# Forming shift and scale of the first modulation on TensorE instead of VectorE

**Profiler page.** How to read it: one execution, slowest core, us unless ns; L and a number is a source line. 1 busy time by engine, 2 the same in 40 slices (tenths; PEclk the granted TensorE clock), 3 DMA queues, 4 the chain that set the end, 5 groups by cost and what they waited for, 6 DMA issues and landing times. The chain is left out here.

```text
span 768.2 us, 9787 instructions; the slowest of 8 cores (757.9 to 768.2 us)
## 1 busy us (share of the span) xinstructions
PE 671.2 (87%) x3421; PEld 497.2 (65%) x3421; DVE 492.1 (64%) x965; ACT 367.2 (48%) x631; POOL 29.9 (4%) x22
## 2 busy tenths in 40 slices
PE   0398877897997999999999998999978989899876
PEld 0277875776876887877888886788545455444432
DVE  2687766585665665545676458663898679765452
ACT  2774353623234245542214858453857666473231
POOL 0000002510000000000000221000000000000000
PEclk9977876776898899999999999999989999899989
DMA  9995644101011011011014835547683969979992
GB/s 244 344 333 173 191 151 147 55 0 56 1 55 55 1 55 56 2 56 55 9 47 107 277 137 205 181 158 260 227 296 142 301 227 319 348 256 341 335 344 84
DMA packets 22992, 127.40 MB, mean 166 GB/s; under 512 B 2944, under 2 KB 3200, under 8 KB 11424
## 3 DMA queue, kind: packets, MB, share of 16 engines
q1 hardware_dynamic: 19120, 115.56, 44.4%
q10 hardware_dynamic: 3536, 10.94, 5.0%
q0 software_dynamic: 288, 0.28, 0.1%
HBM read 123.36 MB, written 2.36 MB: 164 GB/s over the span
## 5 line engine op out<-in xcount | busy, mean ns | idle before, releaser
L1183 PE MATMUL pj<-w_hi,a_hi 128*128 128x512 f32 (+2 forms) x492 | 210.5, 428 | 8.9 <-DVE a_lo L1854 5.5
L1183 PE MATMUL pj<-w_hi,a_lo 128*128 128x512 f32 (+2 forms) x492 | 199.2, 405 | 0.0
L1183 PE MATMUL pj<-w_lo,a_hi 128*128 128x512 f32 (+2 forms) x492 | 199.0, 404 | 0.0
L902 DVE TENSOR_TENSOR w_lo<-raw,w_hi 128x1024 fp32r<-128x1024 f32 x78 | 92.8, 1226 | 48.8 <-ACT w_hi L1475 47.9
L1183 PEld LDWEIGHTS pj<-w_hi,a_hi 128*128 128x128 f32 (+1 forms) x492 | 95.5, 194 | 34.1 <-issue 10.7
L1183 PEld LDWEIGHTS pj<-w_hi,a_lo 128*128 128x128 f32 (+1 forms) x492 | 95.2, 194 | 25.1 <-issue 1.7
L1183 PEld LDWEIGHTS pj<-w_lo,a_hi 128*128 128x128 f32 (+1 forms) x492 | 95.9, 195 | 18.4 <-issue 1.2
L1475 ACT ACTIVATE w_hi<-raw 128x1024 fp32r<-128x1024 f32 x78 | 79.6, 1053 | 43.3 <-DMA raw<-in_weights 29.5
L1529 ACT ACTIVATE arena<-sc,nmax 128x512 f32<-128x512 f32 (+5 forms) x76 | 40.6, 537 | 95.3 <-DVE nmax L2032 49.2
L1430 PE MATMUL po<-arena 128*128 128x64 f32 (+2 forms) x400 | 54.4, 283 | 18.5 <-ACT arena L1619 12.5
L1430 PEld LDWEIGHTS po<-arena 128*128 128x128 f32 (+1 forms) x400 | 50.3, 196 | 23.9 <-issue 14.2
(11 more groups left out here) (270 smaller groups left out, 926.0 us busy)
## 6 DMA issues: line engine op xcount, KB each, us to landing
raw<-in_weights SPq DMA_DIRECT2D x52, 1024.0 KB, 6.4
arena<-in_weights SPq DMA_DIRECT2D x45, 1024.0 KB, 12.8
arena<-in_ada_t SPq DMA_DIRECT2D x12, 1024.0 KB, 21.7
arena<-in_x ACTq DMA_DIRECT2D x4, 512.0 KB, 13.5
arena<-in_x ACTq DMA_DIRECT2D x1, 2048.0 KB, 13.4
x_rows<-arena ACTq DMA_DIRECT2D x4, 512.0 KB, 3.7
arena<-in_mem ACTq DMA_DIRECT2D x1, 1024.0 KB, 15.8
arena<-in_b_gate ACTq DMA_DIRECT2D x6, 136.0 KB
```

Of the source, the lines that this page charges most:

```text
L902: return V.tensor_tensor(lo[:, z].rearrange("p k n -> p (k n)"), raw_ring[pl.raw_slot[u]][:, half], hi[:, z].rearrange("p k n -> p (k n)") ...
L1183: mm = pe.matmul(dst, st[x], mv[y], start=b["first"] and i == 0 and z == 0, stop=b["last"] and i == last and z == 2)
```

**Timings so far.**

- median of 3 runs (lowest, highest): 773.09 us (770.84, 775.45)
- the profiled execution, its time and the span of its slowest core: 770.18 us, 768.2 us
- TensorE busy over the span: 671.2 us (87%)
- VectorE busy, ScalarE busy: 492.1 us (64%), 367.2 us (48%)
- modulation sums on VectorE (line 1842), 24 of 1.22 us: 28.5 us
- low part of a tile of `h` on VectorE (line 1854), 128x512: 0.69 us each
- copy of silu(c) to all partitions by DMA (line 1006): 512 KB
- DMA engines busy, 20 to 60 us: 98% or more

**Computes.**

```python
mod = jax.nn.silu(c) @ w_ada[l] + b_ada[l]          # (1024,) @ (1024, 3072)
shift, scale, gate = jnp.split(mod, 3, axis=-1)
h = rmsnorm(x, g_pre[l]) * (1.0 + scale[:, None, :]) + shift[:, None, :]
proj = h @ w_in[l]
...
x = x + gate[:, None, :].astype(x.dtype) * y        # y comes much later
```

**Change tried.** The weights of shift and scale are laid out by input channel instead, so that a partition holds one input, and a chunk holds two groups of 128 inputs for 512 shift and 512 scale outputs. TensorE multiplies them by silu(c), in four column tiles of 32 that fill one PSUM bank; four chunks sum up in it, and VectorE copies it out. Four small matmuls against a column of ones at two places fold the partial sums and turn them into a column for each group of 128 outputs, and VectorE adds bias and gain as before. The first four chunks serve the first half of the channels, the next four the second half; the sums of the latter run on TensorE behind beats 0, 1, 2 and 3, and their fold behind beat 3. The bank of the sums and that of the folds are those into which the last two tiles of `x` were transposed, so these two transposes now come after the second half's shift and scale. silu is taken on the column form of `c`; the copy over all partitions is formed on TensorE and ScalarE, for gate alone. Two of the four tiles of `x` are scaled on VectorE. The order of the loads changes in places.

```diff
@@ -83,8 +83,14 @@
              tile(a["conv_w_2"].reshape(-1)), tile(a["conv_b_2"]), pair(a["moba_q_gain_2"]),
              pair(a["moba_k_gain_2"]), a["memq_gain_2"][:, None], a["memk_gain_2"][:, None],
              tile(a["ffn_conv_w_2"].reshape(-1)), tile(a["ffn_conv_b_2"]), tile(a["cmp_pe_k"].reshape(-1)),
-             tile(a["cmp_pe_v"].reshape(-1))]
+             tile(a["cmp_pe_v"].reshape(-1)), tile(a["c"][0])]
     return np.ascontiguousarray(np.concatenate(parts, axis=1))
+
+
+def ada_rows(w):
+
+    v = w[:, 0:2 * D].reshape(4, 2, P, 2, 2, 512)
+    return np.ascontiguousarray(v.transpose(4, 0, 2, 1, 3, 5).reshape(8, P, 2, 2 * 512))
 
 
 def token_positions(a):
@@ -743,6 +749,7 @@
         packed_rms = small[:, 144:145]
 
         half_ms = small[:, 146:150]
+        row_of = small[:, 150:152]
         x1o = view(40, 4)
         xo = view(44, 4)
         qT = part(16, 0, 4 * OWN_W, "p (b n) -> p b n", b=4)
@@ -814,11 +821,15 @@
         params_in = sem("params_in")
         x_in = [sem(f"x_in{j}") for j in range(NT)]
 
-        ada_chunk = [0, 1, 4, 5, 2, 3, 6, 7, 8, 9, 10, 11]
         ada_slot = [0, 1, 2, 3, 4, 5, 0, 1, 2, 3, 4, 5]
         ada_in = [sem(f"ada_in{i}") for i in range(6)]
         ada_used = sem("ada_used")
-        crow_in = sem("crow_in")
+        crow_turned = sem("crow_turned")
+        crow_ready = sem("crow_ready")
+        ada_summed = sem("ada_summed")
+        ada_folded = sem("ada_folded")
+        gate_used = sem("gate_used")
+        x_scaled = sem("x_scaled")
         grow_in = sem("grow_in")
         gmem_in = sem("gmem_in")
         high_taken = sem("high_taken")
@@ -1003,23 +1014,26 @@
             def _(sp):
 
                 sp.dma_start(first[:, 0:CST + 5 + N_COLS], t_in["first"]).then_inc(consts_in, 16)
-                sp.dma_start(crow, t_in["c"].broadcast_to([P, D])).then_inc(crow_in, 16)
-                sp.dma_start(raw[:, 0], t_in["weights"][0]).then_inc(raw_in[0], 16)
-
-                ada = t_in["ada_t"].rearrange("(c m p) k -> p c m k", m=2, p=P)
+                gate = t_in["ada_gate"].rearrange("(c m p) k -> p c m k", m=2, p=P)
+
                 def load_ada(i):
                     if i >= 6:
-                        sp.wait_ge(ada_used, ada_slot.index(ada_slot[i]) + 1)
-                    sp.dma_start(ada_t[:, ada_slot[i]], ada[:, ada_chunk[i]]).then_inc(ada_in[ada_slot[i]], 16)
-
-                for i in range(8):
+                        sp.wait_ge(ada_used, i - 5)
+                    sp.dma_start(ada_t[:, ada_slot[i]], t_in["ada_rows"][i] if i < 8 else gate[:, i - 8]
+                                 ).then_inc(ada_in[ada_slot[i]], 16)
+
+                for i in range(2):
+                    load_ada(i)
+                sp.dma_start(raw[:, 0], t_in["weights"][0]).then_inc(raw_in[0], 16)
+                for i in range(2, 6):
                     load_ada(i)
                 sp.dma_start(raw[:, 1], t_in["weights"][1]).then_inc(raw_in[1], 16)
-                load_ada(8)
+                for i in range(6, 8):
+                    load_ada(i)
                 for half in range(2):
                     wait_lo(sp, 0, half)
                 sp.dma_start(raw[:, 0], t_in["weights"][2]).then_inc(raw_in[0], 16)
-                for i in range(9, 12):
+                for i in range(8, 12):
                     load_ada(i)
                 for v, kv in enumerate("kv"):
                     sp.dma_start(w2s[:, v], t_in["cmp_w2_" + kv].rearrange("a (m p) n -> p (a m) n", p=P)
@@ -1104,13 +1118,55 @@
             @block.tensor
             def _(pe):
 
-                for n in range(2 * NT):
+                pe.wait_ge(ready_act, 1)
+                for k in range(D // P):
+                    mm = pe.matmul(sc[k // 4][:, P * (k % 4):P * (k % 4) + P],
+                                   CI["cg"][:, k:k + 1].broadcast_to([P, P]), ident, start=True, stop=True)
+                mm.then_inc(crow_turned, 1)
+
+                def ada_sums(i):
+
+                    pe.wait_ge(ada_in[ada_slot[i]], 16 * ada_slot[:i + 1].count(ada_slot[i]))
+                    for w in range(2):
+                        for kk in range(2):
+                            k, t = 2 * (i % 4) + kk, 32 * (2 * w + kk)
+                            mm = pe.matmul(po[t:t + 32, :], CI["cg"][:, k:k + 1].broadcast_to([P, 32]),
+                                           ada_t[:, ada_slot[i], kk, 512 * w:512 * w + 512],
+                                           start=i % 4 == 0, stop=i % 4 == 3)
+                    mm.then_inc(ada_used, 1)
+
+                def ada_fold(half):
+
+                    pe.wait_ge(ada_summed, half + 1)
+                    for q in range(4):
+                        z = 8 * half + 2 * q
+                        mm = pe.matmul(pt[:, z:z + 2], tmp[:, half, P * q:P * q + P], row_of, start=True, stop=True)
+                    mm.then_inc(ada_folded, 1)
+
+                def turn_x(n):
+
                     half, j = divmod(n, NT)
-                    pe.wait_ge(ready_act, j + 3)
+                    if j < 2:
+                        pe.wait_ge(ready_act, j + 3)
+                    else:
+                        pe.wait_ge(x_scaled, j - 1)
+                    if n == NT:
+                        pe.wait_ge(crow_ready, 1)
+                    if n == 2 * NT - 2:
+                        pe.wait_ge(shift_ready, 2)
                     for q in range(4):
                         mm = pe.transpose(xbank[n][:, P * q:P * q + P],
                                           x0[:, j, 512 * half + P * q:512 * half + P * q + P], ident)
                     mm.then_inc(ready_pe, 1)
+
+                for i in range(3):
+                    ada_sums(i)
+                for n in range(NT):
+                    turn_x(n)
+                ada_sums(3)
+                ada_fold(0)
+                for n in range(NT, NT + 2):
+                    turn_x(n)
 
                 def hidden_layer(b):
 
@@ -1441,6 +1497,12 @@
 
                 for b in beats:
                     projection(b)
+                    if b["b"] < NT:
+                        ada_sums(NT + b["b"])
+                    if b["b"] == NT - 1:
+                        ada_fold(1)
+                        for n in range(NT + 2, 2 * NT):
+                            turn_x(n)
                     for k in b["steps"]:
                         step(k)
 
@@ -1478,26 +1540,31 @@
 
                 for j in range(NT):
                     act.dma_start(x0[:, j], t_in["x"][0, P * j:P * j + P]).then_inc(x_in[j], 16)
-                act.wait_ge(crow_in, 16)
-                done(A(crow, crow, ACT.Silu), ready_act, "r")
+                act.wait_ge(consts_in, 16)
+                done(A(CI["cg"], CI["cg"], ACT.Silu), ready_act, "r")
                 act.wait_ge(ready_dve, DVE_TAB)
                 link(A(rope_s[:], rope_s[:], ACT.Sin))
                 link(A(rope_c[:], rope_c[:], ACT.Sin))
-                high(0, 0)
-                high(0, 1)
+                act.wait_ge(crow_turned, 1)
+                link(A(crow[:, 0:512], sc[0][:], ACT.Copy))
+                done(A(crow[:, 512:D], sc[1][:], ACT.Copy), crow_ready, "crow")
                 for j in range(NT):
                     act.wait_ge(x_in[j], 16)
                     link(A(a_lo[:, 8:10].rearrange("p k n -> p (k n)"), x0[:, j], ACT.Square,
                            accum_out=ss[:, j:j + 1]))
                 done(A(sd, ss, ACT.Sqrt, bias=CI["eps"], scale=1.0 / D), ready_act, "r")
+                high(0, 0)
+                high(0, 1)
                 act.wait_ge(ready_dve, DVE_RMS)
-                for j in range(NT):
+                for j in range(2):
                     done(A(x0[:, j], x0[:, j], ACT.Copy, scale=rr[:, j:j + 1]), ready_act, "r")
                 for n in range(2 * NT):
                     half, j = divmod(n, NT)
                     act.wait_ge(shift_ready, half + 1)
                     if n == 0:
-                        act.wait_ge(ready_pe, 2 * NT)
+                        act.wait_ge(ready_pe, NT + 2)
+                    if n >= NT + 2:
+                        act.wait_ge(ready_pe, n + 1)
                     if half:
                         act.wait_ge(h_taken, n - 3)
                     for q in range(4):
@@ -1833,18 +1900,18 @@
                 link(V.scalar_tensor_tensor(rnd, rope_s[:], -1.0, rope_s[:], ALU.mult, ALU.max))
                 done(V.tensor_scalar(rope_c[:], rnd, -1.0, np.pi / 2, ALU.mult, ALU.add), ready_dve, "r")
 
-                def adaln(i, parts=(0, 1)):
-
-                    s, c = ada_slot[i], ada_chunk[i]
+                def adaln(i):
+
+                    s = ada_slot[i]
                     dve.wait_ge(ada_in[s], 16 * ada_slot[:i + 1].count(s))
-                    for m in parts:
-                        col = CI[("cb", "ca", "cg")[c // 4]][:, 2 * (c % 4) + m:2 * (c % 4) + m + 1]
+                    if i == 8:
+                        dve.wait_ge(crow_ready, 1)
+                    for m in range(2):
```

(41 more changed lines are left out.)

**Effect.** The edit cost 1.8% of the run time.

The changed kernel took 783.09 us (median, 781.75 to 788.78) beside 771.97 us of the kernel before: a ratio of 1.0182, 95% interval 1.0148 to 1.0217. Timed a second time on another occasion it took 779.39 us beside 770.39, ratio 1.0141 (1.0083 to 1.02). The medians are over all runs and the ratios leave out runs in the chip's slower state, so a ratio is not quite the quotient of the medians beside it (783.09 / 771.97 would be 1.0144). The changed kernel is slower by 1.4 to 1.8%, 9 to 14 us.

The account below looks back on a forecast made before the run. The chain from modulation weights to h bounds until about 62 us, then TensorE (87% busy). Second-half shift and scale come 6.5 us later, less perhaps 1 us: 773.1 + 5.5 = 778.6 us, range 770.5 to 784.

Parts of the forecast that it names:

- The start: Before beat 0: copy saves about 1.6 us, 2.8 us after the last landing becomes 3.4; TensorE begins about 1 us earlier.
- The second half's sums on TensorE: Behind beats 0 to 3: four quarter-width matmuls cost 0.5 to 0.9 us, four times that about 2.7 us.
- VectorE's sums: The 20 us removed are mostly hidden: second-half shift and scale were ready at 49.49 us, before TensorE wants them at 51.8.
- The wait behind beat 3: Second half: sums end at 53.5 us; copy, fold, small operations bring shift and scale to about 56, against 49.5.
- The stretch from second shift and scale to the transposes: ScalarE's 13.4 us up to the transposes start 6.5 us later; nothing in it gets shorter but by a fraction.
- The lower clock in the gap: TensorE, idle some 5 us after beat 3, may fall to its lower clock, largely in ScalarE's shadow.
- The carry to the end: After the transposes, bound by TensorE, the 6.5 us delay should reach the end, less perhaps 1 us.
- The rival named beforehand: Full clock at beat 0, quarter-width sums next to nothing, freed VectorE shortens later waits: 769 us; chance of faster 0.15.

**Why the prediction missed in size.**

The forecast was a slower kernel, 778.6 us against 773.1, a loss of 5.5 us. The direction was right and so was the place: the first 75 us, with the second half's shift and scale forced behind beats 0 to 3. The loss was 9 to 14 us, about twice the forecast. The main cause of the measured outcome is that the sums of shift and scale were put behind other work in TensorE's order, in two places, though their weights had landed: the first half's behind the transposes of x, the second half's behind beats 0 to 3 of the projection. With both moved forward, and every sum still on TensorE, the kernel took 769.2 us beside 770.2 of the kernel before, ratio 0.9987, against 1.0141 and 1.0182 of the change as it was made.

**The start: predicted 1 us earlier, measured 2.1 us later.** This is the step that failed in its mechanism. It took off 1.6 us for the copy of c that is no longer loaded, put on 0.6 us for longer work behind the fourth chunk's landing, and took for granted that TensorE would be free. It wasn't: the chunk landed at about 28.1 us, and TensorE came to it only at 32.8, behind 16 transposes that could begin only at 28.8. On the slowest core ScalarE scaled x from 27.6 us, where before the change it had done so from 25.4. Before, it formed the high part of the projection's weights from 16.8 us, as soon as they had landed. The change puts this behind the sums of squares in ScalarE's order, and two chunks ahead of those weights in the queue, so that they landed at 22.7 us and were used at 25.7; what each of the two edits costs was not tried alone.

With the sums and the fold moved ahead of all transposes of x but the first tile's, beat 0 began at 36.3 us instead of 39.4 (37.3 before the change), and the kernel took 775.2 us, ratio 1.0069. That is the 1 us of the forecast, but by luck, as both of its terms were off. By the medians of the cores, the first sums of the fourth chunk began at 28.0 us in this order against 31.0 before the change, 3 us earlier and not 1.6; why the missing copy gives so much is open. From there to shift and scale it took 5.3 us on nearly every core, with TensorE at half clock, against 3.0 us before the change: 2.3 us more and not 0.6.

**The second half's sums on TensorE: predicted 2.7 us, measured 4.0.** The term was mis-sized. The prediction took eight 64-column matmuls in 1.94 us as eight; they are four of the program's, since each float32 matmul shows as two records there (four calls for a chunk show as x8 here as well). A chunk's four matmuls take 0.99 us at full clock, not 0.5 to 0.9. With beats and fold, shift and scale of the second half came 20.3 us after beat 0, against 19.3 forecast.

**VectorE's sums: predicted mostly hidden, but the end of the second half's was not.** The prediction held that the kernel before had shift and scale of the second half before TensorE wanted them. But TensorE waited before beat 4 on every core, 0.4 us on the slowest and up to 2.3 on the others, and the first transposes came 13.4 to 13.5 us behind this shift and scale on each core. So the moment at which VectorE had them ready, 49.1 us, was on the path and could have been improved. The change had it at 59.7, and the best order tried of the TensorE sums only at 48.7.

**The wait behind beat 3: predicted, and it is the larger half of the loss.** The prediction put the second half's sums and their fold behind beats 0 to 3. With the same sums, two chunks behind beat 0 and two behind beat 1, the transposes came at 67.8 us instead of 74.4 and the kernel took 773.9 us, ratio 1.0065. With the second half's sums back on VectorE they came at 66.0, ratio 1.0061. So of the 8.3 us between the change as made and the last of these kernels at the transposes, 6.5 were the place of the sums, and about 1.8 remain with them at the earlier place on TensorE.

**The stretch from second shift and scale to the transposes: predicted unchanged at 13.4 us, measured 14.6.** The prediction left out that the first gate chunk had moved behind the last low part of h on VectorE, where a rotation that the transposes need waits for it. With the gate chunk split as it was before the change, the stretch took 13.8 us; the other 0.4 us are open.

**The lower clock in the gap: predicted, and hidden at beat 4 as expected, but not at beat 0.** Around the start of beat 4 the granted clock was 0.50, the lower of the two levels (1.2 GHz). With the sums moved to beats 0 and 1 it was 1.00 there, and the stretch to the transposes took the same 14.6 us. Beat 0 took 4.4 us on the slowest core behind an idle 3.2 us, and 3.1 us where the engine had been busy up to it. That agrees with what the Trainium skill says in "TensorE: Matmul & The Clock Gate", section "What's actually happening", that a gate sets the clock by how busy the engine has been recently. The kernel before paid for this too: by the medians of the cores its beat 0 took 4.3 us and that of the changed kernel 4.8, so it is hardly a loss of the change. But it is why the better order at the start gained 5.0 us where 3.2 were seen at beat 0: from beat 0 to beat 1, with a chunk's sums between, took 4.0 us instead of 5.8 by the medians of the cores.

**The carry to the end: predicted to lose 1 us.** The delay of 11.8 us at the transposes was 10.6 us at the scores and 9.6 us at the last stage by the medians of the cores, and 10.8 and 7.3 us in a second profile of the changed kernel; the two pairs of total times differ by 11 and 9 us. So roughly 1 to 4 us were given back on the way, or lie in the spread between profiles; which is not shown.

The sum, by the measured terms at the first transposes of a projection: forecast 6.5, plus 3.1 for the start, 1.0 for the way from beat 0 to second shift and scale, 1.2 for the gate sum, makes 11.8 us, which is what was measured. The rival named beforehand, 769 us with early sums, cheap column tiles and a free VectorE, did not happen in this order of work; the kernel with both sums moved forward reached 769.2 us, but beside 770.2 of the kernel before in the same session, which is no faster beyond the measurement.

**What to carry to other kernels.**

Work that moves to an in-order engine inherits a place in that engine's order: before costing it, write down when its inputs land and what stands ahead of it there, for a busy engine is late for data that landed 4 us ago. Busy time taken off an engine, here VectorE's 20 us of sums, is not the measure; what counts is the moment at which the result is ready. That was 59.7 against 49.1 us, and 48.7 with the sums moved forward. If such sums must sit between beats, put them as far forward as their data allow, so that the fold, copy and scaling behind them run under the beats that don't need them.

**What the runs showed of the hardware.**

Four column tiles of 32 did run side by side: a chunk's four float32 matmuls with 512 moving columns took 0.99 us at full clock and 1.93 us at half clock, and four such matmuls of 64 columns, in two column tiles, took 1.94 us in the last stage. The Trainium skill's "TensorEngine Tiling (Array Packing)", section "Theoretical Speedup", gives a tiling factor of two for 64 and of four for 32 columns, up to that speedup; by that rule the narrower tiles cost half as much for the same number of matmuls, and the traces agree.

The fold, four matmuls with only two moving columns, still took 1.05 us; its weight loads, 128x128 each, took 0.97 us of it. With the copy before it (0.69 us) and three 0.17 us operations behind it, 3.6 us passed from the last sum's start at 56.07 to shift and scale at 59.68, for sums that took 1 us.
